# An expert layer's weight stream: three half matrices into the mixer's last stage, the last place's gate weights ahead of place 1

## The chip, the cores and the metric

The kernel runs on one core of one Trainium2 chip. The metric is the device time of one execution in microseconds (us), the median of the runs made. One execution was also taken by the profiler; its rows are shown below.

## What is computed

256 tokens of width 1024 go through a first block (two layers of feed-forward, mixer, feed-forward) and then a second block: one mixer layer (neighbourhood attention and an mLSTM branch, merged and multiplied by `w_out`) and one mixture-of-experts layer with 32 experts, of which each token uses 4. The change lies in the end of the second mixer and in the expert layer. The reference's expert layer, cut to what matters:

```python
logits = (xf @ w_router + b_router)
top_logit, top_e = lax.top_k(logits, TOP_K)             # TOP_K = 4
top_w = jax.nn.softmax(top_logit, axis=-1)
...
def expert_block(args):
    idx, wts, e = args
    xb = x_pad[idx]
    a = _clamped_swiglu(xb @ w_gate[e] + b_gate[e], xb @ w_lin[e] + b_lin[e])
    y = a @ w_down[e] + b_down[e]
    return (y * wts[:, None]).astype(h.dtype)
y = lax.map(expert_block, ...)
out = jnp.zeros((n_tok + 1, D), h.dtype).at[row_tok].add(...)
```

Each of the three matrices of an expert is 1024 x 1024 in f32, 4 MB; all 32 experts are read, 402.7 MB.

## The kernel before

The program is a row of phases; each ends in a barrier of all engines. The queues are written out by hand: every engine runs its own list of instructions and waits on semaphores. Loads go out on SyncE's queue (SP).

**The second mixer** (`mixer2_program`). SP loads weight units of 512 KB, 57 in all, into four buffers `B.raw[:, c % RAW]` with `load(c)` (L1903). The last eight, `c = N_MERGE2 .. N_MIX2 - 1`, are `w_out`; they are called units 0 to 7 here. A unit's buffer comes free when the unit four before it has been split: ScalarE casts the unit to a high part (`upper`, L2141), VectorE subtracts it for the low part (`lower`, L2267), and TensorE multiplies (12 matmuls of 128x512 for a unit, L301 to L303). Between its `lower` steps VectorE also splits a bias table (L1492, L1494). After unit 7, SP loads the router weights `w_r` (128 KB, L1928) and waits for them; then comes the barrier (L168, L171).

**The expert layer** (`moe_phase`). Six buffers `B.wexp` hold one expert: gate, lin, down (kinds g, l, d), each in two halves of 2 MB. A *half* is one such load (`expert_weights`, L2482). The experts are worked in 32 places; place 0 is expert 0, and the expert with the most tokens is swapped into place 12 (`MIDDLE`), so that its second block of 64 tokens falls in the middle of the stage. At the start SP issues the six halves of place 0, waits for the list of places (`ends_ready`, L2520), and then loops over places 1 to 31: for each half it waits until the last block of the place before has used that half (`gate_half`, `lin_half`, `down_half`), and issues the load. Both numbers that this needs are read from SBUF by `value_load`.

TensorE works a block in a fixed order: 32 matmuls on g (helper `wide`, L2605; each half is waited for by itself), 32 on l, the gather of the next block's tokens (L2583), the scatter of the block before (L2613), transposes (L2661, L2591, L2668), 32 matmuls on d. Each of the three has two small bias matmuls or none ahead of it (L2599).

Before the first block, norm, router and choice of experts run on all engines, and VectorE makes the list in a chain of small instructions (L2838 to L2867), most of which wait for the one before (`ch.link`; `ch.did` doesn't wait). The first part of that chain ends in `ends_ready`.

```python
sp.wait_ge(s["ends_ready"], 1)
with sp.Fori(1, E) as e:
    end = sp.value_load(B.ends[0:1, bass.ds(e - 1, 1)], ...)
    expert = sp.value_load(B.order[0:1, bass.ds(e, 1)], ...)
    for kind, used in (("g", "gate_half"), ("l", "lin_half"), ("d", "down_half")):
        for half in range(2):
            sp.wait_ge(s[used], end + half)
            expert_weights(sp, B, I, expert, kind, half, w_in[f"{kind}{half}"])
```

## Time and profile before

| what | value |
|---|---|
| median of 3 runs | 2544.52 us (2541.0 to 2547.8) |
| the profiled execution, its own time | 2543.95 us |
| its span, first to last instruction | 2542.1 us |
| mean granted TensorE clock | 0.994 |
| TensorE busy (matmuls) | 2439.6 us, 96% |
| VectorE busy | 1151.8 us, 45% |
| ScalarE busy | 850.8 us, 33% |
| bytes moved by DMA | 688.91 MB, mean 271 GB/s |
| of them expert weights | 192 loads of 2 MB, 402.7 MB |
| the expert layer | from 1567.5 us to the end |

The profile's page gives busy times by engine, the span in 40 slices and the chain of work that ended last. TensorE is busy nearly all the time, but in the expert layer a busy TensorE is often one that waits inside a block, so the chain and the DMA rate by stretch of time say more than the shares. Times of rows are us from the start of the span; what lies outside the span is 2543.95 - 2542.1 = 1.85 us.

### The profile page before, as it was taken

To read this page: it belongs to the slowest core of one execution; us is meant where nothing else is said; L and a number is where in the kernel's file an instruction comes from. 1 tells how busy PE (TensorE), PEld (TensorE's weight loads), DVE (VectorE), ACT (ScalarE), POOL (GpSimd) and SP (SyncE) were. 2 spreads that over 40 slices of the span, in tenths; PEclk is the share of its full clock that TensorE was granted. 3 is DMA by queue.
4 is the path that set the end of the run, shared out by engine and by line. 5 is a ranking of instruction groups with operands and counts; after the bars stand their busy time and mean duration, and the time that the engine had idled before them with its cause. 6 is when DMAs were issued, how large, how long until landed. Compare 5 with 4: busy or idle time off the path is not lost. (4 is left out here: it accounts for less than half of the span.)

```text
span 2542.1 us, 33040 instructions
## 1 busy us (share of the span) xinstructions
PE 2439.6 (96%) x12771; PEld 1638.1 (64%) x12772; DVE 1151.8 (45%) x1992; ACT 850.8 (33%) x1419; POOL 29.4 (1%) x59
## 2 busy tenths in 40 slices
PE   8999999999999999999899999999999999999997
PEld 7789998888888999888777887333333333333332
DVE  7557746765765774776454567111111111111111
ACT  6345445544534545544344443101000100001001
POOL 0000000000000000000000000000000000000000
PEclk9999999999999999999999999999999999999999
DMA  9664444774664444676341237999998999999997
GB/s 361 234 215 133 141 142 168 271 265 159 239 232 166 150 137 138 214 255 211 137 146 58 75 112 263 419 428 429 429 428 338 429 428 428 428 429 428 428 428 320
DMA packets 113645, 688.91 MB, mean 271 GB/s; under 512 B 20705, under 2 KB 22145, under 8 KB 87841
## 3 DMA queue, kind: packets, MB, share of 16 engines
q1 hardware_dynamic: 105840, 655.95, 66.5%
q0 software_dynamic: 7696, 31.49, 3.5%
q8 instruction: 72, 1.18, 0.2%
q14 instruction: 35, 0.29, 0.0%
q10 hardware_dynamic: 2, 0.01, 0.0%
HBM read 685.27 MB, written 2.12 MB: 270 GB/s over the span
## 5 line engine op out<-in xcount | busy, mean ns | idle before, releaser
L2605 PE MATMUL ps<-wexp_all_second,con_all_whole 128*64 128x512 f32 x3168 | 710.0, 596 | 54.3 <-DMA wexp_all_second<-in_w_lin 50.3
L2605 PEld LDWEIGHTS ps<-wexp_all_second,con_all_whole 128*64 128x64 f32 x3168 | 218.4, 137 | 503.8 <-issue 384.0
L301 PE MATMUL ps<-h_hi_first,w_hi_first 128*128 128x256 f32 x848 | 248.1, 293 | 1.0 <-DVE h_lo_first L256 1.0
L301 PE MATMUL ps<-hi_gu_first,h_hi_first 128*128 128x512 f32 x616 | 244.9, 398 | 0.2 <-DVE lo_gu_first L411 0.2
L302 PE MATMUL ps<-h_lo_first,w_hi_first 128*128 128x256 f32 x848 | 240.9, 284 | 0.0
L303 PE MATMUL ps<-h_hi_first,w_lo_first 128*128 128x256 f32 x848 | 240.8, 284 | 0.0
L303 PE MATMUL ps<-hi_gu_first,h_lo_first 128*128 128x512 f32 x616 | 240.2, 390 | 0.0
L302 PE MATMUL ps<-lo_gu_first,h_hi_first 128*128 128x512 f32 x616 | 240.0, 390 | 0.0
L411 DVE TENSOR_TENSOR lo_gu_first<-raw_gu_first,hi_gu_first 128x1024 fp32r<-128x1024 f32 x182 | 212.7, 1221 | 28.1 <-ACT hi_gu_first L406 28.1
L979 DVE TENSOR_TENSOR w_lo_first<-raw_first,w_hi_first 128x1024 fp32r<-128x1024 f32 x122 | 149.0, 1223 | 130.9 <-ACT w_hi_first L972 129.7
L2913 DVE COPY con_all_whole<-ps 128x512 f32<-128x512 f32 x33 | 22.9, 693 | 353.7 <-PE ps L2605 353.7
L406 ACT CAST hi_gu_first<-raw_gu_first 128x1024 fp32r<-128x1024 f32 x182 | 179.4, 1052 | 6.6 <-DMA raw_gu_first<-in_ffn_wgu 6.6
L2727 ACT ACTIVATE sq_whole<-sq_whole 128x512 f32<-128x512 f32 x33 | 20.8, 630 | 470.9 <-DVE sq_whole L2881 470.9
L301 PEld LDWEIGHTS ps<-h_hi_first,w_hi_first 128*128 128x128 f32 x848 | 163.5, 193 | 7.2 <-issue 5.9
L302 PEld LDWEIGHTS ps<-h_lo_first,w_hi_first 128*128 128x128 f32 x848 | 163.6, 193 | 0.2
L303 PEld LDWEIGHTS ps<-h_hi_first,w_lo_first 128*128 128x128 f32 x848 | 163.4, 193 | 0.0
L648 ACT ACTIVATE sil_first<-ps,stats_whole 128x256 f32<-128x256 f32 x88 | 37.5, 472 | 333.9 <-PE ps L303 333.8
L711 DVE SCALAR_TENSOR_TENSOR hid_first<-ps,stats_whole,sil_first 128x256 f32<-128x256 f32 x88 | 38.9, 480 | 228.0 <-ACT sil_first L648 228.0
L301 PEld LDWEIGHTS ps<-hi_gu_first,h_hi_first 128*128 128x128 f32 x616 | 115.7, 188 | 26.4 <-issue 3.9
L303 PEld LDWEIGHTS ps<-hi_gu_first,h_lo_first 128*128 128x128 f32 x616 | 115.6, 188 | 24.8
L302 PEld LDWEIGHTS ps<-lo_gu_first,h_hi_first 128*128 128x128 f32 x616 | 115.8, 188 | 22.9 <-issue 0.2
L972 ACT CAST w_hi_first<-raw_first 128x1024 fp32r<-128x1024 f32 x122 | 127.6, 1048 | 7.4 <-PE ps L303 4.6
(510 smaller groups left out, 3693.6 us busy)
## 6 DMA issues: line engine op xcount, KB each, us to landing
wexp_all_second<-in_w_gate SPq DMA_DIRECT2D x64, 2048.0 KB, 24.4
wexp_all_second<-in_w_lin SPq DMA_DIRECT2D x64, 2048.0 KB, 25.6
wexp_all_second<-in_w_down SPq DMA_DIRECT2D x64, 2048.0 KB, 21.8
raw_gu_first<-in_ffn_wgu SPq DMA_DIRECT2D x154, 512.0 KB, 4.9
raw_first<-in_w_mix SPq DMA_DIRECT2D x138, 512.0 KB, 3.4
raw_d_first<-in_ffn_wd SPq DMA_DIRECT2D x60, 512.0 KB, 5.7
raw_second<-in_w_mix SPq DMA_DIRECT2D x57, 512.0 KB, 3.4
wada_first<-in_w_ada POOLq DMA_DIRECT2D x48, 512.0 KB, 5.3
```

Source lines behind the costliest of these rows:

```text
L301: nc.tensor.matmul(out, w_hi, x_hi, start=start, stop=False, skip_group_check=True)
L302: nc.tensor.matmul(out, w_hi, x_lo, start=False, stop=False, skip_group_check=True)
L303: return nc.tensor.matmul(out, w_lo, x_hi, start=False, stop=stop, skip_group_check=True)
L406: nc.scalar.copy(hi[slot], raw[slot]).then_inc(s[f"{kind}_hi"], 1)
L411: nc.vector.tensor_tensor(lo[slot], raw[slot], hi[slot].bitcast(F32), ALU.subtract).then_inc(s[f"{kind}_lo"], 1)
L648: nc.scalar.activation(sil[:, t, :], gu[t][:, 0:T], ACT.Silu, scale=rstd(t)).then_inc(s["silu_done"], 1)
L711: nc.vector.scalar_tensor_tensor(hid[:, t, :], gu[t][:, T:2 * T], rstd(t), sil[:, t, :], ALU.mult, ALU.mult).then_inc(s["hid_done"], 1)
L972: nc.scalar.copy(B.w_hi[:, n % SPLIT], B.raw[:, c % RAW]).then_inc(s["hi"], 1)
L979: nc.vector.tensor_tensor(B.w_lo[:, n % SPLIT], B.raw[:, c % RAW], B.w_hi[:, n % SPLIT].bitcast(F32), ALU.subtract).then_inc(s["lo"], 1)
L2605: mm = nc.tensor.matmul(dst[side(half), :], lhs(k), B.wexp[2 * "gld".index(kind) + part][:, k % 4, half * HALF:(half + 1) * HALF], start=( ...
L2727: nc.scalar.activation(B.sg, B.g, ACT.Sigmoid, scale=ALPHA).then_inc(s["sig_ready"], 1)
L2913: nc.vector.tensor_copy(B.y, Y).then_inc(s["y_ready"], 1)
```

## The change

In the mixer's list on SP, each of the last three `load(c)` (units 5, 6, 7) is followed by one half of expert 0: g first half, g second half, l first half (`EARLY`). Ahead of each stand two waits, for the eight merged tiles and for a small transfer of gains, since the halves are written over buffers that these read. To give them room, the mixer's small buffers and the four `raw` buffers are cut out of one `arena`, of which four halves' worth serve as `B.wexp[0..3]` later; other buffers of the expert layer move into space that is spent by then.

In the expert layer SP issues only the other three halves of place 0 at the start. After `ends_ready` it issues two halves into two more buffers, kind "x": the gate weights of place 31. Then the loop runs over places 1 to 30, and place 31 gets l and d only. TensorE's last block reads "x" in the place of "g". So that the last place has one block, the expert with the fewest tokens is swapped into it; VectorE's chain does this ahead of the swap into place 12, and the chain after it is written anew.

The diff, cut to its core:

```diff
             for c in range(1, N_MIX2):
                 load(c)
+                if c >= N_MIX2 - len(EARLY):
+                    sp.wait_ge(s["merged"], KD)
+                    sp.wait_ge(s["gains_out"], 16)
+                    kind, half = EARLY[c - N_MIX2 + len(EARLY)]
+                    expert_weights(sp, B, I, 0, kind, half, w_in[f"{kind}{half}"])
...
-    src = {"g": I["w_gate2"], "l": I["w_lin2"], "d": I["w_down2"]}[kind][e]
-    sp.dma_start(B.wexp[2 * "gld".index(kind) + half].rearrange("p k n -> p (k n)"),
+    src = {"g": I["w_gate2"], "l": I["w_lin2"], "d": I["w_down2"], "x": I["w_gate2"]}[kind][e]
+    sp.dma_start(B.wexp[2 * "gldx".index(kind) + half].rearrange("p k n -> p (k n)"),
...
+EARLY = (("g", 0), ("g", 1), ("l", 0))
...
             for kind in "gld":
                 for half in range(2):
-                    expert_weights(sp, B, I, 0, kind, half, w_in[f"{kind}{half}"])
+                    if (kind, half) not in EARLY:
+                        expert_weights(sp, B, I, 0, kind, half, w_in[f"{kind}{half}"])
             sp.wait_ge(s["ends_ready"], 1)
-            with sp.Fori(1, E) as e:
+            def load_place(e, kinds):
...
+                        if kind in kinds:
+                            sp.wait_ge(s[used], end + half)
+                            expert_weights(sp, B, I, expert, kind, half, w_in[f"{kind}{half}"])
+            last = sp.value_load(B.order[0:1, E - 1:E], min_val=0, max_val=E - 1)
+            for half in range(2):
+                expert_weights(sp, B, I, last, "x", half, w_in[f"x{half}"])
+            with sp.Fori(1, E - 1) as e:
+                load_place(e, "gld")
+            load_place(E - 1, "ld")
...
-                wide(landed, "g", lambda k: B.hg[:, k % 4, side(k // 4)], G, "gate_half", 0)
+                wide(*((16, "x") if last else (landed, "g")), lambda k: B.hg[:, k % 4, side(k // 4)], G, "gate_half", 0)
...
+            ch.link(stt(key, cnt, float(E), iota, ALU.mult, ALU.subtract))
+            ch.link(red(low, key[:, 1:E], AX, ALU.min))
+            ch.link(stt(swap, key, low, B.final, ALU.is_equal, ALU.subtract))
+            ch.did(stt(scratch, cnt, -1.0, swap, ALU.mult, ALU.mult, accum_out=count_back))
+            ch.link(stt(order, iota, -1.0, swap, ALU.mult, ALU.mult, accum_out=low_back))
+            ch.did(stt(by_count, swap, count_back, cnt, ALU.mult, ALU.add))
+            ch.link(stt(first_order, swap, low_back, iota, ALU.mult, ALU.add))
```

**SP's list at the end of the mixer.** Before, from the bias table on (`raw_second<-in_w_mix` are weight units, the last row is the router's):

```order
L1477 DMA con_all_whole<-in_bias 32x2048 x3
L1478 DMA con_all_whole<-in_bias_down 32x1024
L1903 DMA raw_second<-in_w_mix 128x1024 x7
L1928 DMA w_r_second<-in_w_router 128x256
L168 UNCONDITIONAL_BRANCH
```

Now, in the same place (`arena_second<-in_w_mix` are the same units; `in_w_gate` and `in_w_lin` are halves of expert 0):

```order
L1477 DMA con_all_whole<-in_bias 32x2048 x3
L1478 DMA con_all_whole<-in_bias_down 32x1024
L1903 DMA arena_second<-in_w_mix 128x1024 x5
L2487 DMA arena_second<-in_w_gate 128x4096
L1903 DMA arena_second<-in_w_mix 128x1024
L2487 DMA arena_second<-in_w_gate 128x4096
L1903 DMA arena_second<-in_w_mix 128x1024
L2487 DMA arena_second<-in_w_lin 128x4096
L1933 DMA w_r_second<-in_w_router 128x256
L168 UNCONDITIONAL_BRANCH
```

One half now stands ahead of unit 6, two ahead of unit 7, and three ahead of the router's weights, which SP waits for before the barrier.

**SP's list at the start of the expert layer.** Before, up to the first loads of the loop:

```order
L2482 DMA wexp_all_second<-in_w_gate 128x4096 x2
L2482 DMA wexp_all_second<-in_w_lin 128x4096 x2
L2482 DMA wexp_all_second<-in_w_down 128x4096 x2
L2520 UNCONDITIONAL_BRANCH
L2520 ISA
L2521 TENSOR_LOAD ends
```

Now (the wait for `ends_ready` stands at the first `TENSOR_LOAD`, which reads place 31's expert):

```order
L2487 DMA arena_second<-in_w_lin 128x4096
L2487 DMA expert_second<-in_w_down 128x4096 x2
L2539 TENSOR_LOAD con_all_whole
L2539 ISA x2
L2487 ISA
L2487 DMA expert_second<-in_w_gate 128x4096
L2487 ISA
L2487 DMA expert_second<-in_w_gate 128x4096
L2542 UNCONDITIONAL_BRANCH
```

Three of the six first loads are gone from here, and two gate halves, those of place 31, stand behind the list and ahead of the loop.

**VectorE's chain to the list.** Before, its first rows after the pick (the last instruction that the first block's gather and bias wait for):

```order
L2764 CAST pick_second<-con_all_whole 96x64
L2838 TENSOR_SCALAR swap_second<-ps 128x32
L2840 SCALAR_TENSOR_TENSOR swap_second<-ps,swap_second 128x32 x2
L2841 SCALAR_TENSOR_TENSOR swap_second<-ps,con_all_whole 128x32
L2842 TENSOR_REDUCE swapped_second<-swap_second 128x1
```

Now, up to the same search for the largest count:

```order
L2782 CAST pick_second<-con_all_whole 96x64
L2858 SCALAR_TENSOR_TENSOR std_whole<-ps,con_all_whole 128x32
L2859 TENSOR_REDUCE rstd_whole<-std_whole 128x1
L2860 SCALAR_TENSOR_TENSOR std_whole<-std_whole,rstd_whole 128x32
L2861 SCALAR_TENSOR_TENSOR std_whole,rstd_whole<-ps,std_whole 128x32
L2862 SCALAR_TENSOR_TENSOR std_whole,rstd_whole<-con_all_whole,std_whole 128x32
L2863 SCALAR_TENSOR_TENSOR std_whole<-std_whole,rstd_whole,ps 128x32
L2864 SCALAR_TENSOR_TENSOR std_whole<-std_whole,rstd_whole,con_all_whole 128x32
L2865 TENSOR_SCALAR std_whole<-std_whole 128x32
L2866 SCALAR_TENSOR_TENSOR std_whole<-std_whole,con_all_whole 128x32
L2867 TENSOR_REDUCE rstd_whole<-std_whole 128x1
```

From the pick to `ends_ready` there were 17 instructions and there are 24; 16 were waited for (`ch.link`) and 17 are. The swap of the smallest count stands behind the pick, so the first block's gather does not have it ahead.

## Rows read from the trace of the kernel before

**Rows 1.** The page: the chain that ended last, shares of the span
```profile
DMA wexp_all_second<-in_w_lin 22%; PE ps L2605 12%; DMA wexp_all_second<-in_w_down 1%; PE ps L2583 1%; PE ps L2613 1%; PE ps L2661 0%; PE ps L2591 0%; PE ps L2599 0%; PE ps L2621 0%; PE ps L2668 0%; DVE acc_second L2783 0%; DVE kv_second L2924 0%; ACT sq_whole L213 0%; PE ps L2538 0%; DVE kv_second L2797 0%
```

**Rows 2.** Stretches: start:end, us, busy PE PEld DVE ACT POOL, clock, DMA, GB/s
```profile
1547.50:1554.00 6.50, 6.50 (x30) 5.35 (x30) 6.50 (x6) 3.16 (x3) 0.00 (x0) 1.00 0.88 303
1554.00:1567.00 13.00, 12.33 (x55) 9.88 (x53) 7.89 (x7) 3.59 (x4) 0.00 (x0) 1.00 0.01 1
1567.00:1616.00 49.00, 45.46 (x212) 22.66 (x214) 24.77 (x89) 14.24 (x27) 0.00 (x0) 0.90 0.98 411
1616.00:1620.00 4.00, 4.00 (x22) 1.32 (x20) 0.00 (x0) 0.00 (x0) 0.00 (x0) 1.00 0.81 295
1620.00:1952.00 332.00, 313.60 (x1477) 110.61 (x1474) 54.73 (x120) 29.47 (x57) 0.00 (x0) 1.00 1.01 429
1952.00:1965.00 13.00, 13.00 (x66) 5.11 (x68) 1.69 (x5) 1.35 (x3) 0.00 (x0) 1.00 0.01 5
1965.00:2523.00 558.00, 522.75 (x2460) 184.62 (x2458) 89.03 (x192) 51.15 (x99) 0.00 (x0) 1.00 1.01 428
```

**Rows 3.** The chain in order of time, the end: start, us, what
```profile
2459.95 25.63 DMA wexp_all_second<-in_w_lin
...
2494.35 7.09 PE ps L2605 x32
...
2501.45 24.70 DMA wexp_all_second<-in_w_down
...
2526.20 3.68 PE ps L2605 x16
```

**Rows 4.** SP in order of time: start, us, loads issued
```profile
1546.97 0.33 SPq L1903 DMA_DIRECT2D raw_second<-in_w_mix  x1
...
1550.70 0.33 SPq L1903 DMA_DIRECT2D raw_second<-in_w_mix  x1
1551.07 0.43 SPq L1928 DMA_DIRECT2D w_r_second<-in_w_router  x1
1567.50 0.80 SPq L2482 DMA_DIRECT2D wexp_all_second<-in_w_gate  x2
...
1617.84 3.77 SPq L2482 DMA_DIRECT2D wexp_all_second<-in_w_down  x2
```

**Rows 5.** What SP waited for, 1545 to 1600: us in total, times, longest
```profile
SPq L168 <- DMA w_r_second<-in_w_router: 4.3, 1, 4.3
```

**Rows 6.** ScalarE, VectorE and TensorE in order of time, end of the mixer
```profile
1558.26 1.05 ACT L2141 CAST w_hi_second<-raw_second 128x1024 fp32r<-128x1024 f32 x1 [1.67 <-PE ps L303]
...
1558.41 1.21 DVE L2267 TENSOR_TENSOR w_lo_second<-raw_second,w_hi_second 128x1024 fp32r<-128x1024 f32 x1
...
1560.68 1.21 DVE L2267 TENSOR_TENSOR w_lo_second<-raw_second,w_hi_second 128x1024 fp32r<-128x1024 f32 x1
...
1563.45 0.39 PE L301 MATMUL ps<-w_hi_second,h_hi_second 128*128 128x512 f32 x1
...
1565.94 0.39 PE L303 MATMUL ps<-w_hi_second,h_lo_second 128*128 128x512 f32 x1
```

**Rows 7.** VectorE in order of time, start of the expert layer
```profile
1586.61 0.18 DVE L2851 SCALAR_TENSOR_TENSOR swap_second<-con_all_whole,swap_second 128x32 f32<-128x32 f32 x1
...
1587.13 0.18 DVE L2853 TENSOR_SCALAR order<-swap_second 128x32 int32<-128x32 f32 x1
...
1600.17 0.49 DVE L2769 TENSOR_SCALAR con_all_whole<-con_all_whole,slot_second 128x128 f32<-128x128 f32 x2 [1.80 <-issue]
```

**Rows 8.** The chain in order of time, place 1: start, us, what
```profile
1621.23 0.22 PE ps L2599 x2
1621.45 6.87 PE ps L2605 x32
```

**Rows 9.** TensorE in order of time, the last block: l and d
```profile
2514.98 3.65 PE L2605 MATMUL ps<-wexp_all_second,con_all_whole 128*64 128x512 f32 x16 [1.25 <-DMA wexp_all_second<-in_w_lin]
...
2521.92 3.65 PE L2605 MATMUL ps<-wexp_all_second,con_all_whole 128*64 128x512 f32 x16 [0.46 <-ACT con_all_whole L2734]
```

More of the change, by code:

```diff
@@ L2524, in _ @@
                     for half in range(2):
-                        sp.wait_ge(s[used], end + half)
-                        expert_weights(sp, B, I, expert, kind, half, w_in[f"{kind}{half}"])
+                        if kind in kinds:
[7 more added lines that the diff above has]
+            load_place(E - 1, "ld")
             for t in range(TC):
@@ L2801, in _ @@
             ch.did(ts(B.middle, iota, float(MIDDLE), None, ALU.is_equal))
+            ch.did(ts(B.final, iota, E - 1.0, None, ALU.is_equal))
+            ch.did(nc.vector.memset(B.steps, 0.0))
             ch.did(nc.vector.memset(B.cum, 0.0))
@@ L2930, in _, with __init__, __call__ @@
                 stt(B.x[:, t, :], B.htok[:, t, :], B.stats[:, 3, t:t + 1], B.x[:, t, :], ALU.mult, ALU.add).then_inc(s["x_done"], 1)
+ROWS_SIZE, HALF_SIZE = 4 * D, 4 * D
+class Carver:
+    def __init__(self, whole):
+        self.whole, self.at = whole, 0
+    def __call__(self, *shape, dtype=F32):
+        n = int(np.prod(shape))
+        size = n // 2 if dtype == BF16 else n
+        assert self.at + size <= self.whole.shape[1]
+        a = self.whole[:, self.at:self.at + size]
+        self.at += size
+        if dtype != F32:
+            a = a.bitcast(dtype)
+        if len(shape) == 2:
+            a = a.rearrange("p (a b) -> p a b", b=shape[1])
+        return a
 def second_block_program(nc, B, I, out):
@@ L2936, in second_block_program @@
         (B.pick,) = alloc(nc, outer, B, BF16, pick=(3 * E, SLOTS))
-        (B.vec2, B.gains, B.ctx, B.w_r, B.kv) = alloc(
-            nc, outer, B, vec2=(P, NVEC2), gains=(P, 6, KD), context=(P, TC, D), w_r=(P, KD, E), kv=(P, CX, NT2))
+        (B.vec2, B.gains, B.ctx, B.w_r, B.arena) = alloc(
+            nc, outer, B, vec2=(P, NVEC2), gains=(P, 6, KD), context=(P, TC, D), w_r=(P, KD, E), arena=(P, ROWS_SIZE + 4 * HALF_SIZE + 20))
+        take = Carver(B.arena)
+        B.kv = take(CX, NT2)
+        w_in = {f"{kind}{half}": nc.alloc_semaphore(f"expert_{kind}{half}_in") for kind in "gldx" for half in range(2)}
+        B.wexp = [B.arena[:, ROWS_SIZE + n * HALF_SIZE:ROWS_SIZE + (n + 1) * HALF_SIZE].rearrange("p (k n) -> p k n", n=D) for n in range(4)]
         B.rows = B.kv[:, 0:8, :].rearrange("p (n a) c -> p n (a c)", n=4)
```

80 lines of the change are left out of this document (39 added, 41 removed).

## The prediction

> **What bounds the kernel now.** Read the page's chain first: its largest part, 22% of the span, is the DMA of one expert half, lin [rows 1]. Then read the DMA rate by stretch of time [rows 2]. From 1620 to 1952 us it stands at 429 GB/s and from 1965 to 2523 at 428, without a gap; 2.097 MB at 428.5 GB/s is 4.89 us for a half, 29.4 for a place of six. Between the two lies one hole of 13 us at 5 GB/s: place 12 has two blocks, so place 13's loads must wait. So three things set the end: when the stream starts for good, when place 12's second block frees its buffers, and what comes after the last half.
>
> The first stretch can be counted: 332 us at 429 GB/s are 142.4 MB or 67.9 halves, which is 68, the two d halves of place 1 and eleven whole places. So the stream starts for good with **the first d half of place 1**. Its load is issued at 1617.84, when TensorE has used place 0's first d half [rows 4]. Ahead of it went ten halves, 20.97 MB. Up to 1616 the DMA moved 49 x 411 = 20.14 MB, in the next 4 us 295 x 4 = 1.18 MB; 0.35 MB of that is the eleventh half, so it began about 0.8 us before 1620, at 1619.2, 1.35 us after its issue. The reader is to see the 295: before it the DMA idled, waiting for TensorE. The second stretch, 558 us, is 113.9 halves: places 13 to 31 whole, 114. At the end TensorE waits for the last d half (24.70 us from issue to landing, landing at 2526.15), needs 3.68 us for it and is done with d at 2529.88 [rows 3].
>
> **The change, part by part.** *Three halves of place 0 leave the start of the expert layer.* They take 14.7 us off the DMA there, yet place 1's d half still waits for TensorE's use of place 0's d. Place 0's own start hangs on norm, router and choice, not on weights. Alone this gains nothing; it makes room ahead of place 1.
>
> *They enter the mixer's last stage*, on the queue ahead of units 6 and 7 and the router's weights. After unit 7 the DMA was idle there, 1 GB/s from 1554 to 1567 [rows 2]. Count the queue from 1547.5: before, 6.5 us at 303 GB/s, 1.97 MB, were still to come, which is units 5 to 7 (0.524 MB each), the router's 0.13 and 0.27 of unit 4. Unit 5 was issued at 1546.97 and unit 7 at 1550.70 [rows 4], close enough for the queue not to run dry with halves between. Now unit 7 has ended when 0.27 + 3 x 0.524 + 2 x 2.097 = 6.04 MB have passed, and all when 8.27 MB have. For the rate of 2 MB loads I take the nearest row, 428: 14.1 us and 19.3 us, so 1561.6 and 1566.8. From last byte to landing I take 1.4 us: the router's load ended its wait at 1551.07 + 0.43 + 4.3 = 1555.8, its bytes by 1554 [rows 2, 4, 5], so at most 1.8; bounds 1.0 and 1.8. Unit 7 lands at 1563.0, is cast (1.05) and subtracted (1.21) [rows 6], with 0.1 for handing over ready at 1565.3. TensorE began it at 1563.45 and ended at 1566.33; now it ends at 1568.2. Unit 6 lands at 1555.4 + 1.4 = 1556.8 and is cast by 1557.9, ahead of its subtraction at 1558.41, which has VectorE's bias work ahead of it: that covers it, and if the cover were gone, unit 6 would cost less than unit 7 does. The router lands at 1566.8 + 1.4 = 1568.2, the same moment. The next stage began 1.17 us after TensorE's end (1567.50), now at 1569.4: **+1.9 us**. The new waits cost nothing: VectorE merges the last tile ahead of its split of unit 1, which unit 5's load waits for anyway, the gains were sent long before, and behind them stand only SP's own loads. Bounds: nothing, if unit 7 and the router hid after all; above, the queue at the 303 GB/s of this stage's own row, 27.3 us, ending the stage at 1577.4, +9.9. That row is one of 512 KB loads issued one by one, so I stay near 428.
>
> The Trainium skill has a rule against this (DMA: Bandwidth & Descriptors, Where 436 GB/s comes from): for loads from HBM the memory's share of about 358 GB/s per core binds, not the 435 of the fabric. By it the 8.27 MB would take 23.1 us, an estimate from that page, and the stage would shift by 5.7 instead of 1.9. This trace disagrees: 428 GB/s held for 558 us [rows 2].
>
> *Two gate halves of place 31 go out after the list.* The list was done at 1587.31 [rows 7]. VectorE's chain has seven instructions more; at 0.18 us each that is 1.3, less where they don't wait, and I take 1.0 (0.6 to 1.3). SP then reads one number from SBUF: VectorE idled 1.80 us before L2769, where it reads two, so 0.9. With the stage's 1.9 the issue is at 1591.2, the flow 1.35 later at 1592.5, and six halves (two of place 31, four of place 1) end at 1592.5 + 29.4 = 1621.9. Place 1's d half could now start at 1619.2 + 1.9 = 1621.1. So the stream for good slips by a further **+0.8 us** (0 to 1.8). Place 1's l halves land by 1624; TensorE wants the second one halfway through 6.87 us that begin at 1621.45 + 1.9 [rows 8], so that is covered. The part of the chain behind the list only feeds work that waits for TensorE's first g, and its time is hidden.
>
> *Place 31 loses its two gate halves at the end*, 9.8 us of DMA. But TensorE can't use all of it. Place 30's d is done at 2494.35 + 7.09 = 2501.44 [rows 3]; that hangs on place 30's l half, which no part of the change moves beyond the slip above. From there the last block runs without waits: bias 0.22 and g 6.87, bias 0.22 and l 6.87 [rows 8], so l ends at 2515.6. From l to d it took 2521.92 - (2514.98 + 3.65) = 3.29 us [rows 9], d takes 7.09: done at 2526.0. Place 31's last d half would then land about 9.8 us earlier, near 2516.4, ahead of its use at 2522. Against 2529.88 that is **-3.9 us**. Bounds: 0 and -9.8. TensorE's work ends it, no longer the DMA.
>
> The hole at place 12 stays, since the buffers there are freed as before. The new buffers, and the smallest count in the last place, change no work: still 33 blocks, 32 places and one second block.
>
> **Sum.** 1.9 + 0.8 - 3.9 = -1.2 us. The profiled execution took 2543.95, so **2542.8 us**. The median of the runs, 2544.52, is 0.6 above the profiled one and would give 2543.3; the runs themselves spread over 6.8. A measurement of this kernel can tell about 0.3%, 7.6 us, from no change: the forecast is no change that can be told.
>
> **Rivals.** *Faster: the bytes count in full.* If unit 7 and the place 31 loads cost nothing and the end were bound by the DMA still, 9.8 us go: 2534.2. If the stream's start moved as well, five halves or 24.5 us would: 2519.5. For it: the stretches at 428 and 429 look like a pure stream. Against: the 295 at 1616 shows that its start waits for TensorE, and the last block's own work is 24.6 us. Chance 0.05.
>
> *Slower: the queue in the mixer runs slowly.* Place: units 6 and 7 and the router behind 6.3 MB, while TensorE, VectorE and ScalarE all work from SBUF. At 303 GB/s the sum is 9.9 + 0.8 - 3.9 = +6.8, 2550.8, still within 0.3%. It decides below about 295 GB/s. At 250 the 8.27 MB take 33.1 us, the stage begins at 1583.2, +15.7, and the time is 2556.6. For it: the stage's own row of 303. Against: that row is of single loads. Chance 0.07.
>
> *In between: the queue in the mixer runs at a middle rate.* Halfway between the rows' 303 and 428 is 365 GB/s, at which the 8.27 MB take 22.7 us, the stage shifts by 5.3 and the sum is +2.2: 2546.2. The rate in the expert layer speaks against it; chance 0.05, within 0.3%. The Trainium skill's 358 (the page named above) would come out close by, at about 0.4 us more.
>
> *The change doesn't shorten the end at all* (the last block waits for something else, a wait of VectorE or the l halves): +2.7, 2546.7; chance 0.03, within 0.3%.
>
> **How the numbers follow.** The forecast has 0.80, with its own terms from 2539 to 2546. With the two cases inside 0.3% that is 0.88 for no change, 0.05 for faster, 0.07 for slower. The range, 2538 to 2549, takes in these two, the bounds of landing, list and last block, and 3 us by which a median may miss; outside are the two end rivals and the worst bounds.
>
> **What would show it.** Right: three expert loads among the mixer's last units; the expert layer beginning near 1569.4; a DMA hole from about 1585 to 1592; from 1622 on the rate at 428 with the same 13 us hole; the stream over near 2515, and a last block in which no matmul waits for a load. A later start of the expert layer would make the first term wrong, a gap in the last block the third, and a stream that starts for good before 1619 the whole argument.

## The result, and the profile after

The changed kernel takes 2549.78 us (median of 13 runs, 2546.38 to 2553.31); the kernel before took 2544.93 beside it (13 runs). The ratio is 1.0018, with a 95% interval from 1.0010 to 1.0026: slower by 2.5 to 6.6 us. Forecast was 2542.8, a little faster. The profiled execution took 2548.84 us, 4.89 more than that of before.

The page, its first two lines:

```profile
span 2547.0 us, 33053 instructions
...
PE 2445.3 (96%) x12771; PEld 1642.2 (64%) x12772; DVE 1152.2 (45%) x2001; ACT 850.4 (33%) x1419; POOL 29.3 (1%) x59
```

TensorE has the same 12771 matmul records and is busy 5.7 us longer. (A matmul of plain f32 operands stands in the trace as two records: three of the program are x6 in a row further down, and the four of the warm-up x8. The split ones at L301 to L303 are one record each.) The same work that takes longer hints at a lower clock, but waits inside a block count as busy too; the stretches tell which it is.

The stretches of the changed kernel (columns as in [rows 2]):

```profile
1548.00:1552.00 4.00, 4.00 (x19) 3.27 (x19) 4.00 (x4) 2.01 (x2) 0.00 (x0) 1.00 1.03 380
1552.00:1556.00 4.00, 4.00 (x19) 3.32 (x18) 4.00 (x4) 1.05 (x1) 0.00 (x0) 1.00 0.99 413
1556.00:1560.00 4.00, 4.00 (x19) 3.31 (x18) 3.31 (x3) 1.05 (x1) 0.00 (x0) 1.00 1.08 456
1560.00:1564.00 4.00, 4.00 (x19) 3.07 (x17) 2.03 (x2) 0.00 (x0) 0.00 (x0) 1.00 1.01 425
1564.00:1568.00 4.00, 1.00 (x5) 0.76 (x5) 1.22 (x1) 2.53 (x3) 0.00 (x0) 0.99 0.88 367
1568.00:1572.00 4.00, 3.72 (x10) 2.54 (x8) 0.00 (x0) 0.00 (x0) 0.00 (x0) 0.59 0.03 11
...
1588.00:1592.00 4.00, 4.00 (x13) 2.37 (x14) 3.74 (x15) 0.00 (x0) 0.00 (x0) 0.50 0.25 107
1592.00:1596.00 4.00, 3.30 (x9) 0.53 (x5) 3.44 (x25) 0.59 (x1) 0.00 (x0) 0.60 0.00 0
...
1632.00:1960.00 328.00, 308.79 (x1454) 108.86 (x1450) 53.99 (x119) 29.47 (x57) 0.00 (x0) 1.00 1.01 428
1965.00:1973.00 8.00, 8.00 (x42) 2.75 (x40) 1.35 (x5) 0.00 (x0) 0.00 (x0) 1.00 0.00 0
1980.00:2507.00 527.00, 494.38 (x2328) 175.09 (x2326) 83.51 (x183) 48.17 (x94) 0.00 (x0) 1.00 1.01 428
```

The early halves run where [rows 2] shows 1 GB/s, and at a good rate, 425 GB/s. The hole has moved to where the list is made (1588 to 1596), the stream stands at 428 again, and the hole of place 12 is still there (0 GB/s from 1965 to 1973). So far this is what was forecast. Two things are not: TensorE is busy for only 1.00 of the 4 us from 1564 on, and behind that its granted clock is 0.59.

SP in order of time, to be read against [rows 4]; the first row is unit 7, the third the router's weights, the fourth the first load of the expert layer, the fifth place 31's gate weights, the last place 1's d halves:

```profile
1551.21 0.33 SPq L1903 DMA_DIRECT2D arena_second<-in_w_mix  x1
1551.64 0.42 SPq L2487 DMA_DIRECT2D arena_second<-in_w_lin  x1
1552.10 0.44 SPq L1933 DMA_DIRECT2D w_r_second<-in_w_router  x1
1572.90 0.33 SPq L2487 DMA_DIRECT2D arena_second<-in_w_lin  x1
...
1596.61 2.18 SPq L2487 DMA_DIRECT2D expert_second<-in_w_gate  x2
...
1625.36 3.77 SPq L2487 DMA_DIRECT2D expert_second<-in_w_down  x2
```

ScalarE, VectorE and TensorE in order of time, at the end of the mixer, against [rows 6]:

```profile
1558.59 1.05 ACT L2146 CAST w_hi_second<-arena_second 128x1024 fp32r<-128x1024 f32 x1 [4.21 <-DMA arena_second<-in_w_mix]
1564.76 1.04 ACT L2146 CAST w_hi_second<-arena_second 128x1024 fp32r<-128x1024 f32 x1 [5.12 <-DMA arena_second<-in_w_mix]
...
1565.84 1.22 DVE L2272 TENSOR_TENSOR w_lo_second<-arena_second,w_hi_second 128x1024 fp32r<-128x1024 f32 x1 [3.81 <-ACT w_hi_second L2146]
...
1563.73 0.39 PE L303 MATMUL ps<-w_hi_second,h_lo_second 128*128 128x512 f32 x1
1567.12 0.50 PE L301 MATMUL ps<-w_hi_second,h_hi_second 128*128 128x512 f32 x1 [3.00 <-DVE w_lo_second L2272]
...
1568.76 0.63 PE L303 MATMUL ps<-w_hi_second,h_lo_second 128*128 128x512 f32 x1
1569.18 0.63 PE L301 MATMUL ps<-w_hi_second,h_hi_second 128*128 128x512 f32 x1
```

Unit 7's cast now waits 5.12 us for its DMA. TensorE ends unit 6 and stands idle for 3.00 us, until VectorE has unit 7's low part. And then, from the fourth of the unit's twelve on, its matmuls take 0.63 us each, not 0.39, and start 0.43 us apart, not 0.23: the whole unit takes 4.6 us (1567.12 to 1571.72) where it took 2.88.

The end of the chain in order of time, against [rows 3]:

```profile
2494.43 3.65 PE ps L2623 x16
...
2503.16 7.06 PE ps L2623 x32
...
2510.44 6.87 PE ps L2623 x32
...
2517.52 6.87 PE ps L2623 x32
...
2527.67 7.11 PE ps L2623 x32
```

These are the second half of l of place 30, its d, and then g, l and d of the last block. No DMA is left in the last block; from l of place 30 to the last d (2534.78) it is TensorE's own work.

**Four marks.** The traces start at slightly different moments, so the time of an event is taken from the first issue of three small loads late in the mixer (the bias loads, SP L1477 in every kernel; 1534.27 us in the first profile of before, 1534.77 in that of the change). S is SP's first load in the expert layer, D its first load of place 1's d, L the moment at which place 30's second l half has been waited for, E the end of the last d. The table has us from that reference; differences in the text are taken before rounding.

| kernel (profile) | S | D | L | E |
|---|---|---|---|---|
| before, first | 33.2 | 83.6 | 951.4 | 995.6 |
| before, again | 33.2 | 85.5 | 953.1 | 997.6 |
| change, first | 38.1 | 90.6 | 959.7 | 1000.0 |
| change, again | 38.0 | 90.4 | 959.2 | 999.6 |
| buffers and list alone | 33.2 | 86.0 | 954.3 | 998.5 |
| early halves alone | 37.8 | 92.3 | 960.4 | 1004.6 |
| change, wait filled with six | 38.5 | 93.5 | 961.8 | 1002.1 |
| change, wait filled with three | 36.7 | 89.4 | 958.1 | 998.5 |
| early halves behind unit 7 | 33.3 | 86.1 | 954.7 | 995.1 |
| two early halves | 33.3 | 86.0 | 954.8 | 995.2 |
| early halves behind unit 7, without place 31's | 33.3 | 83.6 | 952.0 | 995.5 |
| place 31's gate behind six halves | 33.2 | 83.8 | 960.6 | 1001.0 |
| place 31's gate in the hole | 33.3 | 83.6 | 952.1 | 992.4 |
| place 22's gate in the hole | 33.3 | 85.7 | 945.6 | 989.1 |
| place 12's gate | 33.3 | 85.5 | 953.4 | 996.9 |
| places 5 and 22 | 33.7 | 86.0 | 937.7 | 981.1 |

From first profile to first profile S loses 4.9, from S to D 2.1 more are lost, from D to L 1.3 more, and from L to E 3.9 come back: +4.4. From second to second it is 4.7 + 0.2 + 1.2 - 4.1 = +2.0. S, the slip from D to L and the gain at the end are the same in both pairs; what differs is the time from S to D.

### The profile page after: what moved, and what is told of

The parts are those of the page before. It is cut to its first block and busy times, and to the rows that moved or that the text cites. A ratio compares the mean times of both kernels' runs of the same rounds, so it can differ in the third digit from the quotient of the medians.

```text
span 2547.0 us, 33053 instructions
## 1 busy us (share of the span) xinstructions
PE 2445.3 (96%) x12771; PEld 1642.2 (64%) x12772; DVE 1152.2 (45%) x2001; ACT 850.4 (33%) x1419; POOL 29.3 (1%) x59
## 5 line engine op out<-in xcount | busy, mean ns | idle before, releaser
L2623 PE MATMUL ps<-arena_second,con_all_whole 128*64 128x512 f32 x2080 | 467.9, 595 | 51.8 <-DMA arena_second<-in_w_lin 48.7
L2623 PEld LDWEIGHTS ps<-arena_second,con_all_whole 128*64 128x64 f32 x2080 | 143.3, 136 | 356.4 <-issue 247.8
L301 PE MATMUL ps<-h_hi_first,w_hi_first 128*128 128x256 f32 x848 | 247.7, 292 | 1.0 <-DVE h_lo_first L256 1.0
L301 PE MATMUL ps<-hi_gu_first,h_hi_first 128*128 128x512 f32 x616 | 244.9, 398 | 0.0
L2623 PE MATMUL ps<-expert_second,con_all_whole 128*64 128x512 f32 x1088 | 241.7, 597 | 0.5 <-ACT con_all_whole L2752 0.5
L303 PE MATMUL ps<-h_hi_first,w_lo_first 128*128 128x256 f32 x848 | 240.5, 284 | 0.0
L303 PE MATMUL ps<-hi_gu_first,h_lo_first 128*128 128x512 f32 x616 | 240.2, 390 | 0.0
L2623 PEld LDWEIGHTS ps<-expert_second,con_all_whole 128*64 128x64 f32 x1088 | 75.3, 137 | 144.6 <-issue 137.2
L301 PEld LDWEIGHTS ps<-h_hi_first,w_hi_first 128*128 128x128 f32 x848 | 163.1, 192 | 7.2 <-issue 5.3
L303 PEld LDWEIGHTS ps<-h_hi_first,w_lo_first 128*128 128x128 f32 x848 | 162.9, 192 | 0.0
L301 PEld LDWEIGHTS ps<-hi_gu_first,h_hi_first 128*128 128x128 f32 x616 | 115.7, 188 | 26.2 <-issue 3.2
L303 PEld LDWEIGHTS ps<-hi_gu_first,h_lo_first 128*128 128x128 f32 x616 | 115.6, 188 | 24.8
```

The lines of the kernel that those rows point to most:

```text
L301: nc.tensor.matmul(out, w_hi, x_hi, start=start, stop=False, skip_group_check=True)
L303: return nc.tensor.matmul(out, w_lo, x_hi, start=False, stop=stop, skip_group_check=True)
L2623: mm = nc.tensor.matmul(dst[side(half), :], lhs(k), B.wexp[2 * "gldx".index(kind) + part][:, k % 4, half * HALF:(half + 1) * HALF], start= ...
```

## The experiments

Each kernel was timed in five rounds beside the kernel before on the same chip. A ratio is to that kernel, in brackets its 95% interval; the kernel before had medians of 2546.6 to 2547.9 us in these sittings. All sums below are in us.

### Buffers and list alone

```diff
-EARLY = (("g", 0), ("g", 1), ("l", 0))
+EARLY = ()
...
-            for half in range(2):
-                expert_weights(sp, B, I, last, "x", half, w_in[f"x{half}"])
```

> The change's buffers and its longer list, but none of its loads moved: all six halves of place 0 at the start of the expert layer, place 31 loads g, l and d in its turn. Theory A (the time is lost in the mixer's end: unit 7 lands behind two halves, TensorE idles 3.0 us, its granted clock falls, and the opening of the expert layer runs at it): as before, within 1 us, the expert layer starting 1567 to 1568 us. Rival B (the later list and the loads behind it cost): the list alone is 1 us later but nothing waits for it, so also within 1 us. Rival C (the buffers cut from the arena make instructions slower): most of the 4.9 us.

2547.38, ratio 0.9996 [0.9987, 1.0005]. The arena, the new places of the buffers, the longer chain on VectorE and the sort of the last place cost nothing that can be told.

### Early halves alone

```diff
-            for half in range(2):
-                expert_weights(sp, B, I, last, "x", half, w_in[f"x{half}"])
```

> The early halves in the mixer as in the change, but no gate halves of place 31 ahead of place 1; place 31 loads g, l and d in its turn. Theory A: the expert layer starts 4.9 us later and place 0's first gate matmul 7.0 us later than before, and nothing is given back at the end: +7 us against before. Rival B (the two halves ahead of place 1 hold the stream up): they are gone, so the time is at most 2 us over before.

2551.09, ratio 1.0015 [1.0005, 1.0025]: slower. S is 37.8, as in the change, and nothing comes back at the end (E - L is 44.1, in before 44.3 and 44.5). So the loss lies in this part.

### The wait filled with six unread matmuls

```diff
+                if k == KD - 1:
+                    pe.wait_ge(s["merged"], KD)
+                    for n in range(6):
+                        nc.tensor.matmul(ps[:, 4, :], con("ident"), con("before")[:, 0, :], start=True, stop=True)
```

The six matmuls ahead of unit 7 go to a bank that nothing reads; no output changes.

> The change, with six matmuls whose result nobody reads (128x512, about 0.45 us each) ahead of unit 7 in TensorE's list, so that its wait of 3.0 us is filled with work. They change no output. Theory A: unit 7 still lands as late, but it runs at the full clock (2.9 instead of 4.6 us) and the opening of the expert layer takes 22.8 us again instead of 24.9: 3.8 us less than the change, +1 against before. Rival (the wait is what costs, and the opening is longer for another reason, such as loads in flight or the new buffers): as the change, +4.9.

2549.21, ratio 1.0006 [0.9996, 1.0015]: a miss. The six took 5.31 us where the wait is 3.0 (0.89 us each, not the 0.45 expected), so unit 7 began 1.6 later than in the change. Its matmuls were back at 0.39 us, but S came to 38.5. This shows that the clock can be held up, and says nothing on the time; three were tried next.

### The wait filled with three

(on top of the kernel above)

```diff
-                    for n in range(6):
+                    for n in range(3):
```

> The changed kernel with three unread matmuls ahead of the mixer's last unit, issued after the last tile is merged, so that TensorE's 3.0 us wait there is mostly filled (six of them took 5.31 us in the run before and ran past the wait, so three take about 2.7). They change no output. Theory A (part of the loss is the clock that falls after the wait): the last unit's matmuls take 0.40 to 0.50 us instead of 0.63, the expert layer starts 1 to 1.7 us earlier than in the changed kernel, and the time is 1 to 1.7 us below the changed kernel's on this chip. Rival (the clock there falls for another reason, such as VectorE's and the DMA's work): matmuls at 0.6 us still, and the time is that of the changed kernel or up to 1 us longer.

TensorE in order of time, unit 7 (the first row is the filling, three matmuls in six records):

```profile
1568.41 2.74 PE L2129 MATMUL ps<-con_all_whole 128*128 128x512 f32 x6
1571.36 0.50 PE L301 MATMUL ps<-w_hi_second,h_hi_second 128*128 128x512 f32 x1 [0.22 <-DVE w_lo_second L2276]
...
1574.00 0.39 PE L303 MATMUL ps<-w_hi_second,h_lo_second 128*128 128x512 f32 x1
```

0.22 us of wait are left, the matmuls take 0.39, the unit 3.0 instead of 4.6, which is 1.6 less, and S falls from 38.0 to 36.7, by 1.3. The 0.3 between them is the router's weights: they landed at 1574.57, and with unit 7 over at 1574.39 they are what SP, and with it the barrier, waits for. So the clock makes up 1.6 to 1.7 us of unit 7, and the other 3.2 of the mixer's loss of 4.8 are unit 7's landing. The time was 2547.02, beside 2549.97 for the change on the same chip, but the intervals overlap (1.0009 [1.0000, 1.0019] against 1.0012 [1.0003, 1.0021]), so the step is shown by the trace and not by the times.

### The early halves behind unit 7 and the router's weights

```diff
             for c in range(1, N_MIX2):
                 load(c)
-                if c >= N_MIX2 - len(EARLY):
-                    ...
+            sp.wait_ge(s["merged"], KD)
+            sp.wait_ge(s["gains_out"], 16)
+            for kind, half in EARLY:
+                expert_weights(sp, B, I, 0, kind, half, w_in[f"{kind}{half}"])
             sp.wait_ge(s["r_in"], 16)
```

> The change, with the three early halves issued behind unit 7 and the router's weights instead of between the units. Theory A: units 6 and 7 and the router land as before, the expert layer starts as before (1567.5 us), the three halves (14.7 us) fit into the DMA's idle time; left are the slip of the stream (+0.8 to +1.3) and the gain at the end (-3.9): -2.6 to -3.1 us against before. Rival B: the stream's slip is the loss, and it stays: +1 to +5. Rival C: +4.9.

2542.76, ratio 0.9982 [0.9973, 0.9992]: faster than before. S is back at 33.3 and the end keeps its gain (E - L is 40.3). Between this kernel and the change only the order on the queue differs. Unit 7 landed 6.2 us after its issue here, and 4.4 in the kernel below that has the same order, against 3.5 and 4.6 in the two profiles of before; TensorE comes to unit 7 only later, so nothing waits for it.

### Two early halves

```diff
-EARLY = (("g", 0), ("g", 1), ("l", 0))
+EARLY = (("g", 0), ("g", 1))
```

Now one half, not two, stands ahead of unit 7.

> The changed kernel with two early halves instead of three: place 0's two gate halves go out behind units 6 and 7, so that one half, not two, stands ahead of unit 7 on the queue; the l half is loaded in the expert layer again. Theory A (the loss at the mixer's end is unit 7 landing late behind two halves, and the lower clock after TensorE's wait for it): one half less is 4.9 us earlier for unit 7, which is then ready ahead of TensorE as before; the expert layer's first load is issued 33 to 34 us after the first of the three bias loads, as in the kernel before, not 38, and the time is that of the kernel with the halves behind, -2 to -4 us against before. Rival (any expert half among the mixer's loads delays it, by the rate or by contention with TensorE's operands): the expert layer starts 36 us or more after that reference, and the time is 0 to +2 us against before.

2543.67, ratio 0.9991 [0.9982, 1.0000], S at 33.3. What SP issues at the start of the expert layer, SP in order of time:

```profile
1566.75 0.80 SPq L2487 DMA_DIRECT2D arena_second<-in_w_lin  x2
```

That is 33.3 after the reference (1533.49), as in before. It isn't early halves in the mixer that cost; the second one ahead of unit 7 does. (The third half, ahead of the router's weights, is gone here too; in the change's first profile these landed at 1570.18, ahead of unit 7's end at 1571.72, so it cost nothing there.)

### The early halves behind unit 7, without place 31's

```diff
-            for half in range(2):
-                expert_weights(sp, B, I, last, "x", half, w_in[f"x{half}"])
```

(on top of the kernel two above)

> Place 0's first three halves go out in the mixer behind unit 7 and the router's weights, so that they delay nothing there; place 31's gate halves are loaded in their place as before. Theory A (place 1's d half waits for TensorE's use of place 0's d, so room ahead of it alone gains nothing): within 1.5 us of before. Rival (the stream starts when the bytes ahead of it have passed): three halves less, 14.7 us faster, or as much of it as the list allows.

2547.44, ratio 1.0003 [0.9994, 1.0012]. D is 83.6, L 952.0: room ahead of place 1 gains nothing by itself.

### Place 31's gate weights behind all six halves of place 0

```diff
-EARLY = (("g", 0), ("g", 1), ("l", 0))
+EARLY = ()
```

> No early halves in the mixer; place 31's two gate halves still go out ahead of place 1's loads. Theory A (the early halves only make room ahead of place 1 for these two): the expert layer starts as before, but twelve halves, not ten, stand ahead of place 1's first d half; at 428 GB/s from the layer's start they end about 93 us after the first of the three bias loads, where that d half began at 85 to 87 us before: the stream slips by 6.6 to 8.5 us, the end gains 3.9, together +2.7 to +4.6 us against before. Rival (the stream's start isn't bound by the bytes ahead of it): -3 us against before.

2550.54, ratio 1.0015 [1.0006, 1.0024]: slower. D is as in before, but L - D is 876.8 against 867.7: the stream starts for good 9 later, since twelve halves and not ten stand ahead of it. This is what the early halves are needed for.

### Place 31's gate weights in the hole of place 12

```diff
-EARLY = (("g", 0), ("g", 1), ("l", 0))
+EARLY = ()
...
+            with sp.Fori(1, MIDDLE + 1) as e:
+                load_place(e, "gld")
             for half in range(2):
                 expert_weights(sp, B, I, last, "x", half, w_in[f"x{half}"])
-            with sp.Fori(1, E - 1) as e:
+            with sp.Fori(MIDDLE + 1, E - 1) as e:
                 load_place(e, "gld")
```

> No early halves in the mixer, and place 31's two gate halves are loaded behind place 12's loads, in the 13 us in which the DMA has nothing to do there, instead of ahead of place 1. So the stream's start doesn't slip and the mixer's end is as before. Theory A (the end gains 3.9 us, since TensorE's own last block binds it): -3.9 against before, between -2.5 and -5. Rival 1 (the stream is bound by its bytes to the end): two halves less behind the hole, -9.8. Rival 2 (the new buffers and list cost a microsecond or two themselves, in the opening): -2.

2542.43, ratio 0.9989 [0.9979, 0.9999]. Its stretches at place 12:

```profile
1950.00:1960.00 10.00, 10.00 (x54) 4.07 (x52) 0.55 (x1) 1.35 (x3) 0.00 (x0) 1.00 1.00 426
1960.00:1970.00 10.00, 10.00 (x52) 3.32 (x50) 2.52 (x7) 0.63 (x1) 0.00 (x0) 1.00 0.71 272
```

The hole of 13 us is filled but for 3, L is 952.1 and E 992.4: the end gains 3.9 to 4.1 from L on, with no loss at the mixer's end and no list in the way. The third term of the prediction stands alone here.

### Both kernels once more

> The kernel before, unchanged, for a second profile of it. Question: was its first profile a favourable one at the start of the expert layer? There place 0's first eight warm-up matmuls took 3.68 us and the issue of place 1's first d load came 50.3 us after SP's first load of the expert layer; in the profiles of the three kernels tried first (buffers and list alone, early halves alone, halves behind) these were about 5.4 us and 52 to 55 us. Theory A (the length of this opening varies from run to run with the granted clock, whatever the kernel): a second profile of before can show an opening of 50 to 55 us, and the time of the runs stays at 2544 to 2547. Rival (the new buffers and the new list lengthen the opening themselves): the second profile shows 50.3 again within 0.5, with warm-up matmuls of 3.7 us.

> The changed kernel, unchanged, for a second profile and for its time on the same chip as the three beside it. Theory A (the mixer's end is late by 4.9 us, of which about 1.7 come from TensorE's lower clock after its wait of 3.0 us; the stream slips by a further 1.3; the end gains 3.9): +2 to +5 us against before, with the last unit's matmuls at about 0.6 us each again and the expert layer's first load 38 us after the mixer's first expert-layer reference, the same as in the first profile within 0.5. Rival (the profile of after was an unlucky one): unit 7's matmuls at 0.39 us and the time within 1 us of before.

Before: 2546.12, ratio 1.0000 [0.9991, 1.0009]. The change: 2549.97, ratio 1.0012 [1.0003, 1.0021]. The first profile of before, TensorE in order of time (place 0's warm-up matmuls, whose results nothing reads) and the stretch around it:

```profile
1569.33 3.68 PE L2538 MATMUL ps<-con_all_whole 128*128 128x512 f32 x8
...
1568.00:1572.00 4.00, 4.00 (x21) 2.56 (x21) 3.66 (x8) 1.96 (x5) 0.00 (x0) 1.00 0.90 324
```

The second:

```profile
1566.95 4.99 PE L2538 MATMUL ps<-con_all_whole 128*128 128x512 f32 x8
...
1568.00:1572.00 4.00, 4.00 (x11) 1.74 (x10) 2.90 (x6) 1.30 (x3) 0.00 (x0) 0.80 1.01 430
```

The two stretches begin 0.5 and 3.2 us behind S; both lie mostly in the warm-up, which is four matmuls in eight records. One kernel, one sequence of instructions: once the clock is granted in full here (2.4 GHz), once not (0.80 on the mean of the stretch, so part of it at 1.2 GHz), and from S to D it takes 50.3 or 52.3 us. The time is lost ahead of the pick: from S to the pick's end it takes 16.05 us in the first profile (mean granted clock 0.91) and 17.88 in the second (0.73), and in both profiles of the change it is 17.88 as well (0.74). So up to the pick the change costs nothing that before doesn't show too. Of the eleven profiles of kernels whose mixer ends on time four take 50.3 to 50.6 from S to D and seven 52.2 to 52.8, whatever else they change; the five with the late mixer take 52.5 to 55.1. The Trainium skill says of the gate that what it looks at runs on by itself and doesn't start anew with a kernel, so that the same kernel shows another cold stretch in another run (TensorE: Matmul & The Clock Gate, Part 1: The HAM clock gate). These two profiles agree: 3.68 and 4.99 us for the same eight records. Whether a late mixer makes the long kind likelier, and why two of the five (54.5 and 55.1) are longer than any other, stays open.

### Place 12's gate weights in the extra buffers

The kernel with the halves behind unit 7, but the extra buffers hold the gate weights of place 12, the expert with two blocks, so that place 13's go out during its second block.

```diff
-            last = sp.value_load(B.order[0:1, E - 1:E], min_val=0, max_val=E - 1)
+            most = sp.value_load(B.order[0:1, MIDDLE:MIDDLE + 1], min_val=0, max_val=E - 1)
...
+            with sp.Fori(1, MIDDLE) as e:
+                load_place(e, "gld")
+            load_place(MIDDLE, "ld")
+            load_place(MIDDLE + 1, "g", MIDDLE - 1)
+            load_place(MIDDLE + 1, "ld")
```

> The version that the traces suggest. Place 0's three halves go out behind unit 7 and the router's weights; the two extra buffers hold the gate weights of place 12, the one expert with two blocks, instead of place 31's; so the ordinary gate buffers are free while place 12's two blocks run, and place 13's two gate halves are loaded there, in the 13 us in which the DMA has nothing to do in the kernel before. Theory A (the stream of the loads is the bound from place 1 to the end but for that hole): two halves that move into the opening take 9.8 us off the stream ahead of place 12, two that move into the hole another 9.8, less about 1 us of slip at the start: -18 to -19 us against before, and the hole is 3 to 4 us instead of 13. Rival 1 (the hole only moves, since place 13's other loads wait for the second block all the same): -9 us. Rival 2 (the extra buffers gain only at the end, where TensorE's own last block binds): within 1.5 us of before.

2543.94, ratio 0.9989 [0.9980, 0.9998]: 3 us, not 18. The theory was wrong. Its stretches:

```profile
1920.00:1950.00 30.00, 30.00 (x146) 10.95 (x142) 5.75 (x12) 2.57 (x5) 0.00 (x0) 1.00 1.01 427
1950.00:1960.00 10.00, 10.00 (x52) 4.11 (x50) 0.29 (x2) 1.94 (x4) 0.00 (x0) 1.00 0.51 215
1960.00:1970.00 10.00, 10.00 (x51) 3.38 (x48) 2.92 (x7) 0.63 (x1) 0.00 (x0) 1.00 0.00 0
1970.00:1980.00 10.00, 10.00 (x50) 4.06 (x46) 1.63 (x4) 1.15 (x3) 0.00 (x0) 1.00 0.74 287
```

TensorE is busy 60 of 60 us. Place 13's gate weights went out at 1936, but its l weights had to wait until 1971.8 for TensorE's use of l in the second block; in before the gate weights waited until 1964.2 and l until 1971.2. The hole did not close, it moved by one matrix. What the first profile had hidden is TensorE's own pace. In before, SP's issues of the d halves, which follow TensorE, near the start and near place 12:

```profile
1644.15 3.77 SPq L2482 DMA_DIRECT2D wexp_all_second<-in_w_down  x2
1670.45 3.77 SPq L2482 DMA_DIRECT2D wexp_all_second<-in_w_down  x2
...
1868.85 3.77 SPq L2482 DMA_DIRECT2D wexp_all_second<-in_w_down  x2
1898.22 3.77 SPq L2482 DMA_DIRECT2D wexp_all_second<-in_w_down  x2
```

A place takes TensorE 26.3 us when nothing makes it wait, and the DMA 29.4. TensorE starts ahead of the queue and waits for nothing at first; only then it is slowed to 29.4. A saved load pays at a place only as far as TensorE waits behind it, 3.1 us a place.

### Place 22's gate weights in the hole

```diff
+X_PLACES = (22,)
-EARLY = (("g", 0), ("g", 1), ("l", 0))
+EARLY = ()
...
+                stretch(1, MIDDLE + 1)
+                load_extra(X_PLACES[0])
+            around(MIDDLE + 1, X_PLACES[-1], E)
```

`around` loads l and d of place 22 and, right behind them, place 23's g, which now waits for place 21's use of the buffer alone; TensorE's loop is split at place 22 and reads "x" there.

> No early halves; the two extra buffers hold the gate weights of place 22 instead of place 31's, loaded behind place 12's loads in the 13 us without DMA work; the ordinary gate buffers are then free for place 23 one place earlier. Theory B (what an extra buffer pays is bounded by the waits that TensorE still has behind the place it serves: a place takes TensorE 26.3 us and the DMA 29.4, so each later place waits about 3.1 us; behind place 22 there are eight or nine, some 25 us, more than the 9.8 us of the two halves): -9.8 against before, between -8 and -10.5, and two to three places behind 22 without a wait. Rival 1 (these buffers are worth what they were at the last place): -4. Rival 2 (TensorE catches up and loses it again elsewhere, as when they held place 12's gate): -3 to 0.

2538.37, ratio 0.9966 [0.9954, 0.9979]: 9 us of the 9.8, with an interval from 5 to 12. Stretches of before, and of this kernel:

```profile
2225.00:2275.00 50.00, 46.60 (x220) 16.35 (x216) 8.43 (x19) 4.81 (x10) 0.00 (x0) 1.00 1.01 429
2275.00:2325.00 50.00, 46.20 (x216) 16.48 (x218) 6.74 (x14) 4.84 (x10) 0.00 (x0) 1.00 1.01 429
```

```profile
2225.00:2275.00 50.00, 49.91 (x240) 18.50 (x242) 8.42 (x19) 4.51 (x9) 0.00 (x0) 1.00 1.01 428
2275.00:2325.00 50.00, 49.70 (x238) 17.98 (x236) 8.43 (x20) 5.14 (x10) 0.00 (x0) 1.00 1.01 427
2325.00:2375.00 50.00, 45.32 (x216) 16.02 (x214) 7.43 (x15) 5.14 (x10) 0.00 (x0) 1.00 1.01 429
```

For 100 us TensorE waits almost not at all (99.6 of 100 busy against 92.8), then it waits as before. The same two buffers, filled in the same hole, are worth 9 us at place 22 and 3 to 4 at place 31.

### Places 5 and 22

```diff
+X_PLACES = (5, 22)
...
+                load_extra(X_PLACES[0])
+                around(1, X_PLACES[0], MIDDLE + 1)
+                load_extra(X_PLACES[1], X_PLACES[0])
```

The early halves go behind unit 7 and the router's weights, and the two buffers are used twice.

> As the kernel above, but with place 0's three halves behind unit 7 and the router's weights, and with the two extra buffers used twice: for place 5, loaded ahead of place 1's weights, and again for place 22, in the 13 us without DMA work. Theory B (in the kernel before TensorE waits 17.4 us for lin halves between 1618 and 1975 us, all of it behind place 4; so two halves that go out before the stream starts pay their full 9.8 us if they serve place 5, where place 12's gate paid next to nothing since TensorE had no wait left to lose): -9.8 + 1 for the later start - 9.8, together -18.6 against before, between -16 and -20. Rival 1 (what is gained ahead of place 12 is lost at its two blocks, and only place 22's counts): -9. Rival 2 (the five loops of TensorE's program cost more than they bring): slower than the kernel above by any amount.

2530.04, ratio 0.9929 [0.9915, 0.9942]: 18 us faster than before, the best version of the study. What TensorE waited for from 1618 to 1975 (us in total, times, longest) in before:

```profile
PE ps L2605 <- DMA wexp_all_second<-in_w_lin: 17.4, 16, 1.3
```

and here:

```profile
PE ps L2645 <- DMA arena_second<-in_w_lin: 11.5, 11, 1.2
```

From D to E it takes 895.2 us, in before 912.0: 16.9 less, of 19.6 that four halves are worth.

## Why the prediction was wrong

The sum was 1.9 + 0.8 - 3.9 = -1.2. The traces show 4.7 to 4.9 at the mixer's end, 1.2 to 1.3 in the stream, 3.9 to 4.1 back at the end, and 0.2 to 2.1 from S to D, where the prediction had nothing: +2.0 and +4.4 in the two pairs of profiles, and +4.6 by the first ratio.

- **The step that failed** is the mixer's end, "now it ends at 1568.2", **"+1.9 us"**: it came to 4.7 to 4.9, by two terms that the sum had wrong. *First, the landing of unit 7.* By the change's clock, which runs 0.5 late there (unit 5's load at 1547.47 for 1546.97), unit 7 should have landed, and its cast begun, at 1563.5; the cast began at 1564.76, 1.3 late. The rate was hardly at fault. The five stretches of 4 us from 1548 to 1568 show 380, 413, 456, 425 and 367 GB/s, 8.2 MB in all; an estimate from these has as many bytes as unit 7 needs moved by about 1562.4, where the sum had 1562.1 by this clock. The rest is the 1.4 from there to landing. The trace has a landing signal from each of the 16 DMA engines: 15 of unit 7's came from 1562.79 to 1563.31, ahead of the forecast's 1563.5, and the last at 1564.74. The unit's last eight rows of 4 KB ended one behind the other, 0.16 us apart, until 1564.29: one engine's share, while the others were already on the next half. In all five profiles with the late mixer the last engine is 1.3 to 1.5 us behind the 15 others at unit 7; why, stays open. The row from which the 1.4 was taken has the same in it: of the router's 16 signals in before, 15 had come by 1554.50 and the last at 1555.77. Its last rows moved at 1555.3, in the 1 GB/s of [rows 2], and not "by 1554". *Second, the clock.* TensorE's unit took 4.6 us instead of 2.88, 1.7 that were priced at nothing: a wait of TensorE was reckoned as the wait alone. 1.9 + 1.3 + 1.7 is 4.9, what S shows.
- **The rivals of a slower queue** don't hold. By time +6.8 (303 GB/s, 2550.8) and +2.7 (the end not shortened, 2546.7) come closest, then the **middle rate**, +2.2; that they lie near is luck, since the queue moved its 8.2 MB at 408 GB/s on the mean and the end gained 3.9. The Trainium skill gives both numbers: 358 GB/s per core as the memory's share (DMA: Bandwidth & Descriptors, Where 436 GB/s comes from), and about 425 for a core that streams alone (HBM Reference, Specifications (TRN2)). This kernel runs on one core, and its 425 to 429 GB/s agree with the second.
- **The list and the stream's start** (+0.8, bounds 0 and 1.8) came to 1.2 or 1.3 from D to L. The list itself was priced rightly: from the pick to the list's end it takes 3.75 us in before and 4.76 in the change, 1.0 more as assumed, and SP's load follows 1.07 later (0.9 assumed). About half of the slip is also there in the kernels with the new buffers and list and without place 31's gate ahead of place 1 (L - D of 868.1 to 868.4, in before 867.6 and 867.8). That part is not explained.
- **From S to D** the prediction took the first profile's 50.3 us for the kernel's own. It was a favourable draw: the second took 52.3, the change 52.5 twice, and up to the pick the second profile of before takes as long as the change. So of the +4.4 in the first pair of profiles about 2 are luck and not the change's doing.
- **The end** (-3.9) was right to 0.2, and its reason too: TensorE's own last block binds it. The kernel with place 31's gate in the hole shows it alone.
- **The reading that the stream is the bound** from place 1 on, but for a hole, was half right. It holds for the sum of bytes, but TensorE's 26.3 us a place stand close behind the DMA's 29.4. The two halves at place 31 pay 3.9 of 9.8 for that reason, and the kernel with place 12's gate fell for it once more.
- That the early halves gain nothing by themselves was right: the kernel with them and without place 31's shows it (+0.6 by the medians). What they make room for shows in the kernel with place 31's gate and without them (+3.7).
- **That a change under 0.3% can't be told** was too cautious: with 13 runs of each kernel the interval of the ratio is 0.08% to either side, and the change's 0.18% is clear of it.

The signs were laid out rightly: a later start of the expert layer was named as what would make the first term wrong, and it did.

## What to carry to other kernels

A transfer put ahead of the last small load of a stage delays that load by its whole length, even where the queue was idle behind it: put it behind, and only as much ahead as the small load has slack (here one half of 4.9 us, not two). A load has landed when the last of its 16 DMA engines is done, so leave room for one that lags (here by 1.3 to 1.5 us). A wait of TensorE can cost more than its length, since the work behind it may run at half the clock; a profile of one execution can hold a favourable clock, so take two before a term of one or two microseconds is read from it. An extra buffer is worth what the engine behind it still waits: serve a place with many waits behind it, not the last one, and fill it when the queue has nothing to do.

## What the hardware did that was not expected

- After 3.00 us of idle TensorE ran most of unit 7 at 1.2 GHz in place of 2.4: the granted clock is 0.59 over 1568 to 1572, and from the fourth on the matmuls start 0.43 us apart, where they were 0.23 apart before the wait. With 2.74 us of that wait filled by unread matmuls they stayed 0.23 apart.
- The same kernel had a granted clock of 0.91 or of 0.73 over the same instructions (from S to the pick) in two executions, and the same four warm-up matmuls took 3.68 or 4.99 us.
- 512 KB behind two loads of 2 MB: 15 of 16 DMA engines were done within 0.5 us of one another, the last 1.4 later. The router's 128 KB in before, with no large load ahead, show it too, 1.3.
